# Expert weights loaded in rows of 4 KB instead of 16 KB, with the gate half multiplied ahead of the up half

## The diff under test

Each gate-and-up block now holds one half of the contraction rows (4 chunks of 128) and either the gate or the up columns: four separate runs of 4 KB to a partition, 8 KB per row apart. Each down block is likewise four separate rows of 4 KB to a partition. The size, number, slots and order of the blocks are the same. TensorE multiplies the two gate blocks and the gate bias first, then the two up blocks and the up bias. The contraction index is in natural order, so the gather and the transposes of the activations read contiguous columns, and the gain comes from a vector that the kernel holds already; the separate load of that gain at the start is gone.

```diff
--- before.py
+++ after.py
@@ -209,7 +209,6 @@
         lam_s = sb("lam_s", [P, 4])
         neg_lam = sb("neg_lam", [P, 1])
         w_r = sb("w_r", [P, KC, E])
-        ffn_gain = sb("ffn_gain", [P, KC])
         b_r = sb("b_r", [1, E])
         fin_gain = sb("fin_gain", [P, D])
         head_squares = fin_gain[:, 0:T].rearrange("p (t d) -> p t d", t=TT)
@@ -267,7 +266,7 @@
             sem("aT_ready"), sem("aT_done"), sem("wT_ready"), sem("wT_done"))
         y_ready, y_done, added, rank_moved = sem("y_ready"), sem("y_done"), sem("added"), sem("rank_moved")
         out_ready, stored = sem("out_ready"), sem("stored")
-        N_SMALL, CONSTS = 14, 12
+        N_SMALL, CONSTS = 13, 12
         bias_in = sem("bias_in")
 
 
@@ -338,8 +337,6 @@
             sp.dma_start(nat(RES), x[0].rearrange("(t p) d -> p t d", p=P)).then_inc(x_in, 16)
             def small_inputs():
 
-                sp.dma_start(ffn_gain[:, :].rearrange("p (j k) -> p j k", k=2),
-                             norm_ffn[0].rearrange("(j p k) -> p j k", p=P, k=2)).then_inc(small_in, 16)
                 sp.dma_start(b_if_c[:, :], b_if[0].rearrange("(g h) -> h g", g=2),
                              allow_slow_non_contiguous=True).then_inc(small_in, 16)
                 sp.dma_start(lam_row, diff_lambda.rearrange("l a d -> l (a d)")
@@ -360,13 +357,16 @@
                     block_done(sp, BLOCKS.index(("bm", 1)))
                     sp.dma_start(nat(MEMN), mem[0].rearrange("(t p) d -> p t d", p=P)).then_inc(mem_in, 16)
 
-            gu = w_gu[0].rearrange("e (j p k) n -> p e j (k n)", j=4, p=P)
-            dn = w_dn[0].rearrange("e (j p k) n -> p e j (k n)", j=2, p=P)
+            gu = w_gu[0].rearrange("e (h k p) n -> p e h k n", h=2, p=P)
+            dn = w_dn[0].rearrange("e (h k p) n -> p e h k n", h=2, p=P)
 
             def load_block(e, slot, j):
 
-                src = gu[:, bass.ds(e, 1), j, :] if j < 4 else dn[:, bass.ds(e, 1), j - 4, :]
-                sp.dma_start(ring[:, slot, :], src.rearrange("p e n -> p (e n)")).then_inc(w_loaded[slot], 16)
+                part, h = j // 2, j % 2
+                src = (gu[:, bass.ds(e, 1), h, :, part * D:(part + 1) * D] if part < 2
+                       else dn[:, bass.ds(e, 1), h, :, :])
+                sp.dma_start(ring[:, slot, :].rearrange("p (k n) -> p k n", k=4),
+                             src.rearrange("p e k n -> p (e k) n")).then_inc(w_loaded[slot], 16)
 
             def load_again(before, e, lead, j):
 
@@ -1030,7 +1030,7 @@
             def gathered(value):
 
                 dve.wait_ge(xg_ready, value)
-                gain = ffn_gain[:, :]
+                gain = vec[:, VCOL["norm_ffn"]:VCOL["norm_ffn"] + KC]
                 dve.tensor_tensor(xg[:, :, :], xbank[:, :].rearrange("p (k c) -> p k c", c=CAP),
                                   gain.unsqueeze(2).to_broadcast([P, KC, CAP]), ALU.mult).then_inc(xg_done, 1)
 
@@ -1332,8 +1332,7 @@
 
                 for kk in chunks:
                     for t in range(TT):
-                        rows = nat(H2)[:, t, :].rearrange("p (j c k) -> p j k c", j=4, k=2)[:, kk // 2, kk % 2, :]
-                        last = pe.matmul(xbank[:, kk * CAP:(kk + 1) * CAP], rows,
+                        last = pe.matmul(xbank[:, kk * CAP:(kk + 1) * CAP], nat(H2)[:, t, kk * P:(kk + 1) * P],
                                          pick[:, t, :], start=t == 0, stop=t == TT - 1)
                 if kk == KC - 1:
                     last.then_inc(xg_ready, 1)
@@ -1363,25 +1362,23 @@
 
                     arrived.append((i * TURNS + (turns + 1 + (NB // 2 if slot < 2 else 0))) * 16)
                 pe.wait_ge(xg_done, e + (made + 1))
-                banks = ((gbank, g_ready), (ubank, u_ready))
-                for j in range(4):
-                    pe.wait_ge(w_loaded[slots[j]], arrived[j])
-                    for part, (dst, ready) in enumerate(banks):
-                        for k in range(2):
+                for part, dst, ready in ((0, gbank, g_ready), (1, ubank, u_ready)):
+                    for h in range(2):
+                        j = 2 * part + h
+                        pe.wait_ge(w_loaded[slots[j]], arrived[j])
+                        for kk in range(4):
                             for half in range(2):
-                                c = k * 2 * D + part * D + half * HALF
-                                last = pe.matmul(dst[half * CAP:(half + 1) * CAP, :], xg[:, 2 * j + k, :],
-                                                 ring[:, slots[j], c:c + HALF], start=j + k == 0, stop=False)
-                        if part == 1:
-                            last.then_inc(w_used, 1)
-                        if j == 3:
-                            if part == 0:
-                                pe.wait_ge(sel_ready, n)
-                            for half in range(2):
-                                c = part * D + half * HALF
-                                last = pe.matmul(dst[half * CAP:(half + 1) * CAP, :], sel[:, :], bgu[:, c:c + HALF],
-                                                 start=False, stop=True)
-                            last.then_inc(ready, 1)
+                                last = pe.matmul(dst[half * CAP:(half + 1) * CAP, :], xg[:, 4 * h + kk, :],
+                                                 ring[:, slots[j], kk * D + half * HALF:kk * D + (half + 1) * HALF],
+                                                 start=4 * h + kk == 0, stop=False)
+                        last.then_inc(w_used, 1)
+                    if part == 0:
+                        pe.wait_ge(sel_ready, n)
+                    for half in range(2):
+                        c = part * D + half * HALF
+                        last = pe.matmul(dst[half * CAP:(half + 1) * CAP, :], sel[:, :], bgu[:, c:c + HALF],
+                                         start=False, stop=True)
+                    last.then_inc(ready, 1)
                 pe.wait_ge(pickw_ready, n)
                 for t in range(TT):
                     last = pe.transpose(tbank[:, t * P:(t + 1) * P], pickw[:, t, :], ident[:, :])
@@ -1392,8 +1389,7 @@
                 pe.wait_ge(wT_done, n)
                 pe.wait_ge(a_ready, n)
                 for c in range(4):
-                    last = pe.transpose(tbank[:, c * P:(c + 1) * P],
-                                        A_.rearrange("p (q c) -> p c q", c=4)[:, c, :], ident[:, :])
+                    last = pe.transpose(tbank[:, c * P:(c + 1) * P], A_[:, c * P:(c + 1) * P], ident[:, :])
                 last.then_inc(aT_ready, 1)
                 gather(range(4, 6))
                 pe.wait_ge(aT_done, n)
```

## The computation

```python
def moe(h, w_r, b_r, w_gu, b_gu, w_dn, b_dn):      # w_gu (32, 1024, 2048), w_dn (32, 1024, 1024)
    ...
    def expert(acc, p):
        wgu, bgu, wdn, bdn, c = p
        gu = t @ wgu + bgu
        gate = jnp.minimum(gu[:, :D_FF], SWIGLU_LIMIT)
        up = jnp.clip(gu[:, D_FF:], -SWIGLU_LIMIT, SWIGLU_LIMIT)
        y = ((up + 1.0) * (gate * jax.nn.sigmoid(SWIGLU_ALPHA * gate))) @ wdn + bdn
        return acc + c[:, None] * y, None
```

## Where the time went without the edit

| what | value |
|---|---|
| median of 3 runs | 1440.81 us (1436.47 to 1440.83) |
| the profiled execution: time, span | 1436.47 us, 1434.7 us |
| PE busy, share of the span | 1388.2 us, 97% |
| PE weight loads, DVE, ACT busy | 56%, 29%, 24% |
| 560 to 1380 us: DMA share, rate, granted PE clock | 1.01, 428 GB/s, 1.00 |
| ring<-in_w_gu: loads, KB each, median us to landing | 128, 2048.0, 10.2 |
| ring<-in_w_dn: loads, KB each, median us to landing | 64, 2048.0, 11.6 |

### Profiler output for the unedited kernel

The page is one execution under the profiler, slowest core; times in us unless marked ns, Lnnn a source line. Parts: engine busy times, 40 slices in busy tenths (PEclk is TensorE's granted clock), DMA queues, the critical chain, the costliest instruction groups (busy, mean ns, idle before and its releaser), DMA issues.

```text
span 1434.7 us, 18510 instructions
## 1 busy us (share of the span) xinstructions
PE 1388.2 (97%) x7752; PEld 807.7 (56%) x7752; DVE 419.2 (29%) x769; ACT 337.9 (24%) x521; POOL 33.5 (2%) x59
## 2 busy tenths in 40 slices
PE   8899999999969999999999999999999999999996
PEld 7799899998947444444444444444444444444442
DVE  5744665656353111121111111121111111111112
ACT  4565475844441100011000100011000100011001
POOL 1000000000140000000000000000000000000000
PEclk9899999999989899999999999999999999999998
DMA  8244444456555699999999999999999999999950
GB/s 273 81 155 176 153 141 174 150 177 219 192 202 220 278 419 421 426 428 427 429 428 426 429 428 427 428 428 428 428 427 427 429 425 428 428 427 430 427 251 32
DMA packets 62895, 470.65 MB, mean 328 GB/s; under 512 B 6375, under 2 KB 6592, under 8 KB 38240
## 3 DMA queue, kind: packets, MB, share of 16 engines
q1 hardware_dynamic: 61550, 469.52, 79.5%
q0 software_dynamic: 96, 0.39, 0.1%
q10 hardware_dynamic: 1202, 0.08, 0.1%
HBM read 468.93 MB, written 1.05 MB: 328 GB/s over the span
## 4 chain that ended last, share of the span: by engine, by line
PE 92%; DVE 4%; ACT 2%; issue 1%; DMA 0%; SPq 0%; ACTq 0%; DVEq 0%
PE bank L1373 31%; PE bank L1141 22%; PE bank L1404 16%; PE bank L1336 9%; PE bank L1414 4%; PE bank L1382 4%; PE bank L1395 2%; PE bank L1180 1%; PE bank L1387 1%; ACT halves L532 1%; DVE halves L747 1%; PE bank L1123 1%; DMA b_r<-in_b_router 0%; DVE stat L1002 0%; PE bank L1328 0%
## 5 line engine op out<-in xcount | busy, mean ns | idle before, releaser
L1373 PE MATMUL bank<-ring,mat 128*64 128x512 f32 x2048 | 454.8, 597 | 0.0
L1373 PEld LDWEIGHTS bank<-ring,mat 128*64 128x64 f32 x2048 | 144.8, 138 | 301.3 <-issue 301.3
L1141 PE MATMUL bank<-hi,halves 128*128 128x256 f32 x1280 | 234.5, 284 | 2.6 <-DVE lo L771 1.7
L1404 PE MATMUL bank<-ring,work_t 128*64 128x512 f32 x1024 | 226.8, 595 | 0.0
L1141 PEld LDWEIGHTS bank<-hi,halves 128*128 128x128 f32 x1280 | 200.9, 192 | 3.6 <-DVE lo L771 2.3
L696 ACT ACTIVATE work<-work 128x512 f32<-128x512 f32 x32 | 20.2, 630 | 732.1 <-DVE work L1055 732.1
L1141 PE MATMUL bank<-lo,halves 128*128 128x256 f32 x640 | 181.0, 283 | 0.0
L1055 DVE TENSOR_SCALAR work<-bank 128x512 f32<-128x512 f32 x32 | 22.1, 691 | 436.4 <-PE bank L1382 436.4
L1336 PEld LDWEIGHTS bank<-mat,mat 128*128 128x128 f32 x1056 | 132.3, 197 | 26.4 <-issue 26.4
L1404 PEld LDWEIGHTS bank<-ring,work_t 128*64 128x64 f32 x1024 | 70.7, 137 | 130.1 <-issue 127.9
L747 DVE TENSOR_TENSOR halves<-ring,halves 128x2048 fp32r<-128x2048 f32 x56 | 126.3, 2289 | 57.9 <-ACT halves L532 57.9
(11 more groups left out here) (227 smaller groups left out, 788.9 us busy)
## 6 DMA issues: line engine op xcount, KB each, us to landing
ring<-in_w_gu SPq DMA_DIRECT2D x128, 2048.0 KB, 10.2
ring<-in_w_dn SPq DMA_DIRECT2D x64, 2048.0 KB, 11.6
ring<-in_w_in SPq DMA_DIRECT2D x16, 2048.0 KB, 7.8
ring<-in_wkv_x SPq DMA_DIRECT2D x4, 2048.0 KB, 8.7
ring<-in_w_branch_m SPq DMA_DIRECT2D x2, 2048.0 KB, 7.9
ring<-in_w_branch_d SPq DMA_DIRECT2D x2, 2048.0 KB, 8.5
ring<-in_w_out SPq DMA_DIRECT2D x2, 2048.0 KB, 7.8
ring<-in_wq_x SPq DMA_DIRECT2D x2, 2048.0 KB, 8.9
```

The costliest lines, as they stand in the source:

```text
L1141: last = pe.matmul(out, still(a, kk), moving(b, kk), start=kk + a + b == 0, stop=kk == KC - 1 and a == 1)
L1373: last = pe.matmul(dst[half * CAP:(half + 1) * CAP, :], xg[:, 2 * j + k, :], ring[:, slots[j], c:c + HALF], start=j + k == 0, stop=False)
L1404: last = pe.matmul(tbank[half * CAP:(half + 1) * CAP, :], work_t[:, c * P + h * CAP:c * P + (h + 1) * CAP], ring[:, slots[4 + h], c * D + ...
```

## Timing with the edit

The edit cost 0.8% of the run time.

Five runs of the changed kernel took 1444.81 to 1452.6 us, median 1450.69, against a median of 1440.36 us before (1436.47 to 1440.83). The ratio is 1.008, 95% interval 1.0058 to 1.0101: about 10 us slower.

A forecast was written before the change was run, and what follows sets the result against it. The prediction took TensorE to bound the expert stage, with the DMA engines just as full. From 1440.8 us it took 1 us at the start and added no stall: about 1440 us, range 1435 to 1459.

The forecast's parts named there:

- No stall, about 1440 us: Expert stage: loads at 415 to 425 GB/s, above the 416 limit, so TensorE never waits; 1440 us, chance of same time 0.58.
- A fixed cost per row: Weight loads: pessimistic estimate fitted to 386 GB/s at 2 KB and 428 at 16 KB, giving 409 at 4 KB.
- 415 to 425: Expert weight loads: the GB/s expected at rows of 4 KB, in place of the fitted 409.
- TensorE and the DMA engines both full, the latter keeping up by a hair: Expert stage before: TensorE busy 819.72 of 820 us, DMA at 427 GB/s, share 1.01, landing falling from 11.4 to 10.2 us.
- The ring hides some 25 us of late blocks: Expert loads: issued at least 36 us ahead, landing in about 11, so some 25 us of delay can build up unseen.
- TensorE's work per expert is the same: Expert stage: same matmuls and operand sizes, so no change from 29.44 us per expert.
- the dependent steps: Around each expert's activation: steps that the gather covers, claimed to keep their length because the last up bias still precedes it.
- The earlier gate brings nothing: Expert stage: gate first gives VectorE and ScalarE an earlier start that nothing on the chain asks for; no gain.
- the start 1 us: Kernel start: one issue of 0.58 us leaves the chain and the 7.12 us wait may shrink; about 1 us gained.
- The slower side, 1458 us: Expert stage: at 409 GB/s the 403 MB take about 43 us more, 25 hidden; about 1458 us, chance of slower 0.34.

## Looking back

### Why the prediction missed: the row size costs more rate than it allowed, and TensorE gained

The main cause: at four rows of 4 KB per partition the 16 DMA engines carry 410 GB/s, at one row of 16 KB they carry 428, and TensorE asks for 427 to 430. The ring of nine slots hid the deficit for about 20 of the 32 experts, and then TensorE waited for blocks, 14.0 us in all. With the new loads alone the kernel took 1450.6 us, the whole loss; with the new program of TensorE and the old loads it took 1433.8 us; before it took 1440.4 us; changed, 1450.7 us.

- **"No stall, about 1440 us": wrong.** The failed step is the rate. A fixed cost per row, fitted to the start of the kernel (386 GB/s at 2 KB) and to the expert stage (428 at 16 KB), had given 409 GB/s at 4 KB. The prediction set that aside for 415 to 425, on the thought that the 2 KB rows at the start come one stream at a time and lie further apart. No row bore that out. The measured rate was 410. Rows of 4 KB with no gaps between them also gave 410 and 1450.5 us, so at 4 KB the distance between rows does not matter; whether distance or the single stream costs anything at 2 KB was not run. At 8 KB the same formula, refitted to 410 and 428, gave 422, and 422 was measured.
- **TensorE and the DMA engines both full, the latter keeping up by a hair: right, and it was the warning.** A DMA share of 1.01 beside a PE busy for 819.72 of 820 us says that neither has anything to spare. The landing times told which one led: they fell slowly (11.4 to 10.2 us) in the kernel before, so the engines carried only just more than was asked. After the change they climbed from 14.9 us and TensorE began to wait at 1079 us.
- **The ring hides some 25 us of late blocks: about right.** In the changed kernel the deficit was 30.72 - 29.24 = 1.48 us per expert (its pace with waits less its pace without). It ran about 19.7 experts, from 502 to 1079 us, before the first wait: about 29 us hidden. With rows of 8 KB the deficit is 12.58 MB / 422 GB/s - 29.24 = 0.58 us per expert, 18 us over 31 experts, under that limit; TensorE never waited and the kernel took 1432.4 us.
- **"TensorE's work per expert is the same": wrong by 0.2 us per expert.** Sizes and counts are the same, but the gather's instructions took 273 ns instead of 280 and the transposes of the activations 280 instead of 303 when they read neighbouring elements. Nor did the gather cover the dependent steps as before: its piece in front of the transposes became 0.10 us shorter, and TensorE sat idle 0.10 us behind it, which took back about what the transposes had gained. With the strided reads put back into the kernel that has TensorE's new program and the old loads, the time returned to 1440.2 us from 1433.8. That is a gain of 6 to 7 us that the prediction did not have. In the changed kernel it only brought TensorE to the DMA engines' pace sooner.
- **The earlier gate brings nothing, the start 1 us: the first right, the second not seen in the time.** With the old loads and the strided reads both put back, only the order, the gain vector and the missing small load were left of the change, and the ratio was 0.9997 (0.9987 to 1.0007). The 1 us expected from the missing load lies inside that interval. TensorE's wait for small loads at the start was 5.4 us in the traces of both kernels with that load and 4.0 to 5.2 us in the five without it.
- **The slower side, 1458 us: the right mechanism, with two terms too far apart.** It was the sum that should have led. It had 43 us of slower streaming, 25 of them hidden, so 18 lost. The run to hold it against is the one with the new loads and TensorE's old program, at 1450.6 us: 10 lost. There an expert took 30.72 us instead of 29.44 once the waits began; 1.28 us over 31 experts are 40 us, and the first wait came at 1172 us, 22.7 experts after the first one's down product, so 29 us were hidden. TensorE's gain has no part in the difference: with it and without it the time was 1450.7 and 1450.6 us, since at the end the DMA engines set the pace.

The Trainium skill, "DMA: Bandwidth & Descriptors", section "Why small descriptors are slow (HBM only)", tells of a fixed cost of about 3 cycles per packet beside one cycle per 32 bytes. By that figure, as an estimate, 128 of 131 cycles carry data at 4 KB and 512 of 515 at 16 KB, so 428 GB/s would become 421. The runs agree with a fixed cost per row, but they show a larger one. The profile counts 136,095 packets after and 62,895 before, 73,200 more, close to the 73,728 rows more of the expert weights, so a row goes as a packet of its own. If the load is spread evenly, one of 16 engines takes 4096 x 16 / 410 = 159.8 ns for a row of 4 KB and 8192 x 16 / 422 = 310.6 ns for a row of 8 KB; two rows of 4 KB cost 319.6, so one row more costs 9.0 ns. The measurement decides: at 421 GB/s, as an estimate, the deficit would be 12.58 MB / 421 GB/s - 29.24 = about 0.65 us per expert, 20 us over 31 experts, and the ring would have hidden it.

The Trainium skill, "SBUF — State Buffer", section "Door 1: The DMA port swizzle", says of reads from SBUF: "So how far you can stride for free depends on dtype: 4 fp32". The trace of this kernel differs: reading every second element cost the gather 7 ns in 280, every fourth the transposes 22 ns in 302.

### What to carry to other kernels

Where a stream of weights and TensorE are both full, turn the pace into a rate (bytes of one round over its length) and ask what the new row size carries; fit a cost per row to rows of two sizes in the trace, and don't discount the fit without a row that says so. A ring hides a deficit only until its lead is used up: lead in time divided by deficit per round gives the round in which the waits begin, and the trend of the landing times shows the deficit long before any wait does (here the rise was plain at 560 us and the first wait came at 1079). A layout may be good on one side and bad on the other: here the contiguous reads were worth 6.4 us with the old loads (1433.8 against 1440.2 us) and nothing with rows of 4 KB (1450.7 against 1450.6 us), where the DMA engines set the pace at the end; and rows of 8 KB, tried for their time only, lost nothing (1432.4 us).

### What the hardware showed that was not expected

With rows of 4 KB the time to landing stopped rising at about 23.8 us, from some 760 us on, although the deficit went on; and SyncE's own issue of a load grew from 0.37 to about 4.7 us. From there on the ring's lead was used up in the issue, and no longer showed in the landing times. The chain of waits of the changed kernel:

```profile
1086.37 4.71 SPq L368
1091.08 0.05 issue
1091.33 4.71 SPq L368
```

As an estimate, at 410 GB/s 23.8 us are 9.8 MB in flight, about 4.7 blocks or 2,400 rows. With rows of 8 KB landing reached 28.4 us, 12.0 MB or about 1,460 rows, and TensorE was never late for it; there two of the last issues took 0.88 and 0.56 us in place of 0.37. A limit on what may be in flight would hold up the issue like this. Whether it counts rows is not shown: the first signs at 8 KB, with 1,460 rows, speak against a plain limit of 2,400. It cost nothing here: the DMA engines stayed full, and the rate, not the issue, set the pace. So a chain of waits that names SyncE's queue for 41% of the span can mean full DMA engines behind it.
